# Differential attention and projections in one stage, router columns stationary, mixed weights as fill

**Profile.** How to read it: one execution, slowest core, us unless ns; L and a number is a source line. 1 busy time by engine, 2 the same in 40 slices (tenths; PEclk the granted TensorE clock), 3 DMA queues, 4 the chain that set the end, 5 groups by cost and what they waited for, 6 DMA issues and landing times. The chain is left out here.

```text
span 1471.4 us, 32096 instructions; the slowest of 8 cores (1432.2 to 1471.4 us)
## 1 busy us (share of the span) xinstructions
PE 1191.9 (81%) x11335; PEld 690.5 (47%) x11335; DVE 728.2 (49%) x1604; ACT 761.8 (52%) x1035; POOL 427.9 (29%) x468
## 2 busy tenths in 40 slices
PE   0899997999999969993999988987645999998500
PEld 0344443666666624442665545444422455666400
DVE  2476662556565661113415446678852333333288
ACT  2254445999999912222868888997201222222132
POOL 0244442111111101111002222443634355555210
PEclk9999998999999989996858898999866999999855
DMA  9566543566565537776446765755215578999697
GB/s 181 134 156 138 132 92 57 75 82 78 73 81 81 74 60 79 79 84 116 114 87 114 130 107 94 139 80 117 65 57 192 202 237 284 317 303 330 215 328 319
DMA packets 75535, 209.17 MB, mean 142 GB/s; under 512 B 12396, under 2 KB 19436, under 8 KB 67184
## 3 DMA queue, kind: packets, MB, share of 16 engines
q0 software_dynamic: 55936, 153.14, 51.3%
q1 hardware_dynamic: 19440, 53.91, 11.8%
HBM read 240.84 MB, written 84.41 MB: 221 GB/s over the span
## 5 line engine op out<-in xcount | busy, mean ns | idle before, releaser
L1262 ACT ACTIVATE s_PTf<-pair 128x1024 bf16<-128x1024 f32 (+1 forms) x288 | 273.4, 1001 | 65.7 <-PE pair L371 58.8
L352 ACT ACTIVATE s_PT<-pair 128x1024 bf16<-128x1024 f32 (+1 forms) x288 | 261.5, 1032 | 6.3 <-PE pair L371 5.8
L371 PE MATMUL pair<-s_QT,s_KT 64*128 64x256 bf16 (+1 forms) x2304 | 239.6, 286 | 26.7 <-ACT s_PTf L1262 9.6
L843 PE MATMUL bank<-s_V,s_PT 128*128 128x129 bf16 x2240 | 177.6, 222 | 5.8 <-DVE s_PT L362 5.7
L843 PEld LDWEIGHTS bank<-s_V,s_PT 128*128 128x128 bf16 x2240 | 128.2, 98 | 65.1 <-issue 64.5
L1514 PE MATMUL bank<-s_Vp,s_PTf 128*128 128x65 bf16 x2240 | 131.9, 207 | 16.1 <-DVE s_PTf L362 10.9
L1514 PEld LDWEIGHTS bank<-s_Vp,s_PTf 128*128 128x128 bf16 x2240 | 95.8, 105 | 87.2 <-issue 87.1
L371 PEld LDWEIGHTS pair<-s_QT,s_KT 64*128 64x128 bf16 x2304 | 76.3, 95 | 112.8 <-issue 76.7
L317 PE MATMUL bank<-s_Oflat,s_hT 128*128 128x512 bf16 x512 | 122.1, 383 | 0.0
L1305 DVE TENSOR_TENSOR s_Vp<-s_V,s_eb 128x1040 bf16<-128x1040 bf16 (+1 forms) x80 | 94.5, 1216 | 7.7 <-PEq L882 7.7
L1693 ACT ACTIVATE s_sg<-pair 128x288 f32<-128x288 f32 (+7 forms) x64 | 28.2, 444 | 124.3 <-PE pair L317 110.6
(11 more groups left out here) (289 smaller groups left out, 1944.8 us busy)
## 6 DMA issues: line engine op xcount, KB each, us to landing
s_Oflat<-xb SPq DMA_DIRECT2D x36, 512.0 KB, 5.4
wg_scratch<-wg POOLq DMA_DIRECT2D x64, 256.0 KB, 5.2
wu_scratch<-wu POOLq DMA_DIRECT2D x64, 256.0 KB, 5.2
wd_scratch<-wd POOLq DMA_DIRECT2D x64, 256.0 KB, 5.0
s_xT<-xT SPq DMA_DIRECT2D x16, 512.0 KB, 5.2
out<-s_xgT SPq DMA_DIRECT2D x16, 512.0 KB, 8.4
hm_scratch<-s_hmb SPq DMA_DIRECT2D x16, 256.0 KB, 2.3
s_wdb<-ys_scratch POOLq DMA_DIRECT2D x4, 1024.0 KB, 21.7
```

What stands on the lines that cost most here:

```text
L352: e.activation(out=PT[:, g % RING, :].rearrange("p (z n) -> p z n", z=2)[:, :, 0:n], in_=pairs[g % 2][:, :].rearrange("p (z n) -> p z n", ...
L371: mm = e.matmul(out=banks[2 * (g % 2) + z][:, k * 256:(k + 1) * 256 - q0], lhsT=KT[64 * z:64 * z + 64, kb // 8, st["d"], (kb % 8) * 128:(k ...
L843: mm = e.matmul(out=banks[4 + 2 * (u % 2) + z][:, q * 129:(q + 1) * 129], lhsT=PT[:, g % RING, at0:at0 + 128], rhs=V[:, st["kb"] + k, st[" ...
L1262: e.activation(out=PT[:, g % RINGF, :].rearrange("p (z n) -> p z n", z=2)[:, :, 0:n], in_=pairs[g % 2][:, :].rearrange("p (z n) -> p z n", ...
```

**Timings so far.**

- median of 3 runs: 1486.4 us
- profiled execution, its own time: 1473.06 us
- span of its slowest core (core 2): 1471.4 us
- spans of the 8 cores: 1432.2 to 1471.4 us
- PE, ACT, DVE, POOL busy: 81%, 52%, 49%, 29%

**Reference program.**

```python
h = rmsnorm(x, norm_attn_g)
q_d, k_d, v_d, q_f, k_f, v_f, f_logit = split(h @ w_in)      # 4 + 8 heads
# group A: differential attention, rotary, mask by chunks of 64
w = softmax(q1 @ k1.T * scale) - lam * softmax(q2 @ k2.T * scale)
o_d = rmsnorm(w @ v_d, diff_norm_g) * (1 - lam_init)
# group B: forgetting attention, causal
cum = cumsum(log_sigmoid(f_logit + b_forget))
o_f = softmax(q_f @ k_f.T * scale + cum[t] - cum[s]) @ v_f
x = x + concat(o_d, o_f) @ w_out
hm = rmsnorm(x, norm_ffn_g)
g_logits = hm @ wg_r + bg_r           # 4 groups
e_logits = hm @ we_r + be_r           # 16 experts: 20 router columns in all
# best group, two best experts in it, y = sum of combine * expert(hm)
x = x + y
return rmsnorm(x, norm_final_g)
```

**Patch.** The block of group B's projections is merged into that of differential attention: each engine runs on from one to the other, with waits for what they share (banks, tiles). The scratch of the projections lies in the PT ring. The order of the first projections changes a little. All these blocks get `no_gpsimd_drain=True`. The x part of the router's logits is done for pairs of token tiles, with the 20 columns stationary and 256 tokens streaming; the result (20 x 256) is copied and turned back by two small matmuls. In the planner the mixed-weight matmuls get a modelled wait for their transfer of 20 us, and router x work an urgency by its tile in place of the last rank. The norm is done in halves, w_out is fetched at other steps, and the first four token gathers are issued at the end of the stage rather than in the next.

```diff
@@ order_work
     for k in range(8):
-        job("PE", ("m", k), 0.5, [("m", k - 1)] * (k >= 1), 0.0)
+        job("PE", ("m", k), 0.5, [("m", k - 1)] if k else [("wot", 0)], -10.0)
+    job("SP", ("wo", 0), 0.1, [("m", 7)])
...
-        for k in range(4):
-            job("PE", ("x", p, k), 0.47, ([("x", p, k - 1)] if k else [("xt", p), ("m", 7)] + [("x", p - 1, 3)] * (p >= 1)), 100.0 + p)
-        job("DVE", ("keep_x", p), 0.25, [("x", p, 3)])
+        if p % 2 == 0:
+            n = p // 2
...
+            for k in range(8):
+                job("PE", ("x", n, k), 0.48, [("x", n, k - 1)] * (k >= 1) + [("xt", n, k // 4)] * (k % 4 == 0) + [("back", n - 1)] * (n >= 1 and k == 0), 2 * n + 0.2)
+            job("DVE", ("keep_g", n), 0.45, [("x", n, 7)] + [("keep_x", n - 1)] * (n >= 1))
+            job("PE", ("back", n), 0.7, [("keep_g", n)], 2 * n + 0.1)
...
-                ready[n] = max(done[a] + (6.0 if a[0] in ("xt", "home") else 0.12 if engine[a] != engine[n] else 0.0 if engine[a] == "PE" else 0.06)
+                ready[n] = max(done[a] + (20.0 if a[0] in ("wot", "wo") else 6.0 if a[0] in ("xt", "home") else 0.12 if engine[a] != engine[n] else 0.0 if engine[a] == "PE" else 0.06)
@@ differential attention, then projections, in one block
-                    with nc.Block() as block:
+                    with nc.Block(no_gpsimd_drain=True) as block:
...
                             e.wait_ge(wf_in[0], 64)
+                            e.wait_ge(s["powered"], NS)
                             for k in range(4):
                                 keys(k)
...
+                            e.wait_ge(s["evacuated"], NU)
                             e.wait_ge(wf_in[1], 64)
@@ forgetting attention
-                                e.wait_ge(s["powered"], 18 + 4 * c)
+                                e.wait_ge(s["powered"], 22 + 2 * c)
                                 e.dma_start(out=wo[:, c, :], in_=w_out[:, c, :]).then_inc(wo_in, 16)
...
-                            e.wait_ge(widx_ok, 1)
+                            e.wait_ge(index_ok, 1)
                             weight_rows(e, wgb_d, 0, wg0, w0_in[0])
                             weight_rows(e, wub_d, 0, wu0, w0_in[1])
+                            e.wait_ge(hm_out, 16 * 16)
+                            e.wait_ge(index_ok, 2)
+                            for t in range(4):
+                                token_rows(e, t)
...
-                            def route_x(p, k, bank):
-                                if k == 0:
-                                    e.wait_ge(xT_in[p % 2], 16 * (p // 2 + 1))
-                                for c in range(2 * k, 2 * k + 2):
-                                    mm = e.matmul(out=bank[:, 0:20], lhsT=xT[p % 2][:, c, :], rhs=grw[:, c, :], start=(c == 0), stop=(c == 7))
-                                if k == 3:
-                                    mm.then_inc(x_done, 1)
+                            def route_x(n, c, bank):
+                                if c % 4 == 0:
+                                    e.wait_ge(xT_in[c // 4], 16 * (n + 1))
+                                mm = e.matmul(out=bank[0:20, 0:256], lhsT=grw[:, c, :], rhs=xT[c // 4][:, c % 4, :], start=(c == 0), stop=(c == 7))
+                                if c % 4 == 3:
+                                    mm.then_inc(x_done, 1)
+
+                            def route_back(n, bank):
...
+                                for q in range(2):
+                                    mm = e.matmul(out=bank[:, 256 + 20 * q:276 + 20 * q], lhsT=GT[n % 2][0:20, 128 * q:128 * q + 128], rhs=idf[0:20, :],
+                                                  start=True, stop=True, skip_group_check=True)
+                                mm.then_inc(x_done, 1)
```

More of the change, by code:

```diff
@@ L114, in job @@
         engine[key], cost[key], urgent[key] = eng, us, urgency
-        needs[key] = [a for a in after if a in engine or a[0] in ("value", "evac", "place", "tell", "project", "norm", "logit", "exp", "score")]
+        needs[key] = [a for a in after if a in engine or a[0] in ("value", "evac", "place", "tell", "project", "norm", "logit", "exp", "score", "o")]
     first_of = {st["u"]: g for g, st in reversed(list(enumerate(steps)))}
@@ L137, in order_work @@
         home = [("score", 30 + 60 * (p // 2))] if p < 4 else [chunks[sum(len(weigh_chunks(i)) for _, i in units[:8 * (p // 4)]) - 1], ("score", last_of[8 * (p // 4) - 1])]
-        job("SP", ("xt", p), 0.5, [("x", p - 2, 3)] * (p >= 2))
         job("SP", ("home", p), 0.5, home)
-        for k in range(4):
-            job("PE", ("x", p, k), 0.47, ([("x", p, k - 1)] if k else [("xt", p), ("m", 7)] + [("x", p - 1, 3)] * (p >= 1)), 100.0 + p)
-        job("DVE", ("keep_x", p), 0.25, [("x", p, 3)])
+        if p % 2 == 0:
+            n = p // 2
+            for h in range(2):
+                job("SP", ("xt", n, h), 0.5, [("x", n - 1, 4 * h + 3)] * (n >= 1))
+            for k in range(8):
+                job("PE", ("x", n, k), 0.48, [("x", n, k - 1)] * (k >= 1) + [("xt", n, k // 4)] * (k % 4 == 0) + [("back", n - 1)] * (n >= 1 and k == 0), 2 * n + 0.2)
+            job("DVE", ("keep_g", n), 0.45, [("x", n, 7)] + [("keep_x", n - 1)] * (n >= 1))
+            job("PE", ("back", n), 0.7, [("keep_g", n)], 2 * n + 0.1)
+            job("DVE", ("keep_x", n), 0.25, [("back", n)])
         job("PE", ("o", p), 0.65, [("evac", a)] + [("o", p - 1)] * (p >= 1) + [("logit", p - 2)] * (p >= 2), p + 0.5)
@@ L174, in reader @@
             return ("add", p, key[2] // 4)
-        return {"m": ("keep_m", 0), "x": ("keep_x", p), "o": ("keep_o", p), "logit": ("take", p), "rank": ("place", p, 0),
+        return {"m": ("keep_m", 0), "x": ("keep_x", p), "back": ("keep_x", p), "o": ("keep_o", p), "logit": ("take", p), "rank": ("place", p, 0),
                 "tell": ("keep_table", p)}[kind]
@@ L221, in order_work @@
         else:
-            order[e].append(k + (bank.get(("place", k[1], 0) if k[0] == "place" else k),))
+            order[e].append(k + (bank.get(("place", k[1], 0) if k[0] == "place" else ("keep_x", k[1]) if k[0] == "keep_g" else k),))
         now[e] = done[k] = t + cost[k]
@@ L740, in build @@
                     units, steps, last_of = paired
-                    with nc.Block() as block:
+                    room = PT[:].rearrange("p r n -> p (r n)").bitcast(F32)
+                    temp = room[:, 0:160].rearrange("p (c n) -> p c n", c=8)
+                    zc = room[:, 160:416].rearrange("p (a b) -> p a b", a=32)
+                    zp = room[:, 416:928].rearrange("p (a b c) -> p a b c", a=8, b=8)
+                    gs = room[:, 928:960].rearrange("p (a b) -> p a b", a=4)
+                    cz = room[:, 960:1024].rearrange("p (a b) -> p a b", a=8)
+                    Fpos = room[:, 1024:1280].rearrange("p (a b) -> p a b", a=32)
+                    cq = room[:, 1280:1344].rearrange("p (a b) -> p a b", a=8)
+                    wK, wV, wQ = wKf, wVf, wQf
+                    k_done = sem(at, "k_done")
+                    k_kept = sem(at, "k_kept")
+                    v_done = sem(at, "v_done")
+                    v_kept = sem(at, "v_kept")
+                    gate_exp = sem(at, "gate_exp")
+                    dve_step = sem(at, "dve_step")
+                    summed = sem(at, "summed")
+                    ref_ok = sem(at, "ref_ok")
+                    eb_ok = sem(at, "eb_ok")
+                    act_jobs = []
+                    for blk in range(8):
+                        act_jobs += [("V", blk, tt) for tt in range(4)]
+                        if blk % 2 == 0:
+                            act_jobs += [("Q", blk, d) for d in range(4)]
+                    act_no = {j: k for k, j in enumerate(act_jobs)}
+                    with nc.Block(no_gpsimd_drain=True) as block:
                         @block.sync
@@ L760, in _ @@
                                     fetch_wf(k // 5)
+                            for k in range(44):
+                                e.wait_ge(k_done, 32 * k // 44 + 1)
+                                turn_weights(e, 88 + k)
                         @block.scalar
@@ L765, in _ @@
                             attn_act(e, s, PT, steps)
+                            ztf = zt[:].rearrange("p a b -> p (a b)")
+                            e.activation(out=ztf, in_=ztf, func=AF.Exp, scale=-1.0).then_inc(gate_exp, 1)
+                            e.wait_ge(gate_exp, 1)
+                            e.activation(out=ztf, in_=ztf, func=AF.Ln, bias=1.0).then_inc(gate_exp, 1)
+                            ebf = eb[:].rearrange("p a b c -> p (a b c)")
+                            e.wait_ge(s["valued"], NS)
+                            for k, (kind, blk, a) in enumerate(act_jobs):
+                                if k == 30:
+                                    e.wait_ge(eb_ok, 1)
+                                    e.activation(out=ebf, in_=ebf, func=AF.Exp)
+                                e.wait_ge(v_done, k + 1)
```

(115 more changed lines are left out.)

164 lines of the change are left out of this document (42 added, 122 removed).

**After the run.** New time over old: 0.961, so faster.

The changed kernel takes 1427.01 us (median of 4 runs, 1416.35 to 1519.77) against 1483.26 us before (now 4 runs, 1476.93 to 1535.84). The ratio is 0.961, 95% interval 0.9514 to 0.9707. The comparisons, and the times of the experiments, leave out executions in which one die's four cores were slowed, and where a profile has such a die its stage medians are those of the other die ("four cores").

A forecast was written before the change was run, and what follows sets the result against it. TensorE was taken to bound projections, ScalarE's exponentials and TensorE both nearly full in attention. Terms 8, 14, 11, 5, 4 and 2 sum to 44 us; 42 off 1486.4 gives 1444, lowered to 1440 us, range 1412 to 1468.

The forecast's parts named there:

- Merging differential attention and the projections: Between differential attention and the projections behind it: one stage removes nearly all of TensorE's 8.58 us idle, 8 us.
- Mixed weights as fill: Head of forgetting attention: mixed-weight matmuls held back as fill let the scores go on during 15.40 us of idling, 14 us.
- The stretch at clock 0.50: From 735 to 775 us: without idle gap and thin router matmuls the clock returns, 40 us become about 29; least sure.
- Router work out of the tail: Stage's tail: leftover router work of 1.84 and 3.58 us moves forward into the attention, some fill also cheaper, 5 us.
- Early gathers: Before the first expert's transposes: token gather issued ahead of the stage's end removes part of the 11.72 us wait, 4 us.
- No emptying of GpSimd's queues: Stage ends: leaving out the emptying of GpSimd's queues saves 2 us.
- The experts give back a few us: Expert stage behind: unchanged, with its weight and result transfers, may give back a few us, so 44 us become 42.
- The way to the slow side: Forgetting attention: 256-column router matmuls delay exponentials, clock falls to 0.50 elsewhere for longer, giving 1518 us; chance of slower 0.04.

**Why the prediction was right in the whole, and where its steps missed.**

The forecast was 1440 us, 1412 to 1468, faster by over 2% with a chance of 0.72. Measured were 1427.01 us, a ratio of 0.961 (0.9514 to 0.9707). The sum of the steps was 44 us; the stages of the two profiles, core by core, show 21.6 + 30.9 + 4.1 = 56.6 us before the experts.

The main cause: forgetting attention became 31 us shorter (393.3 to 362.4 us, median of the cores), because its opening gap of 15.40 us closed and its time at the low clock, counted with that gap, fell from 122 to 40 us a core; and the way from differential attention to its first score became 21.6 us shorter. Of the single parts, put alone into the kernel before, the router part took 21.1 us off forgetting attention and the mixed weights as fill 15.1 us; together with all else they bring 31. With the mixed weights first again and the router's matmuls thin again, but all else as changed, the kernel still took only 0.9773 of the time before (0.9638 to 0.9908), against 0.961. So these two carry about half of the gain; the rest lies mainly in the way between the two attentions.

Point by point:

- **Merging differential attention and the projections, 8 us from an idle gap of 8.58 us.** Right in mechanism, mis-sized. With the queues still emptied, merging took 14.4 us off (162.0 to 147.6). The step counted the gap alone, and left out what hung on it: the 32 matmuls behind it ran in 8.74 us at a granted clock of 0.80 and now take 7.07 us at 1.00, and a second wait of TensorE in the projections, 3.90 us for VectorE's sums, is gone in the new order. 8.58 + 1.67 + 3.90 = 14.15 us.
- **Mixed weights as fill, 14 us from the wait of 15.40 us.** Right. The wait is 1.53 us now; with these matmuls put first again forgetting attention took 13.3 us more, and made fill in the kernel before they took 15.1 us off.
- **The stretch at clock 0.50, 11 us.** Right that the thin 20-column matmuls are in its cause, wrong that it needs the gap ahead of it, and mis-sized. With the gap put back alone, 21.52 us long, the clock was 1.00 in every row from 700 to 760 us. With the thin matmuls put back alone, the low-clock time rose from 40 to 96 us a core, with full 0.50 over 20 us in which TensorE was busy 20.00 us. With the router part alone in the kernel before, it fell from 122 to 45 us, gap and all. What it is worth in time is less sure: forgetting attention took 5.6 us more with the thin matmuls put back, 8.1 us more with the gap open as well, and 21.1 us less with the whole router part in the kernel before, where placing and norm changed too. The term of 11 us was taken from 40 us of one core and lies between these. The Trainium skill ("TensorE: Matmul & The Clock Gate", What's actually happening) says that the clock gate is set by how busy the array has been recently. The trace agrees for idle time: the clock was 0.50 while TensorE was busy 0.93 of 16 us. Busy time as the profile counts it does not tell the rest: TensorE was busy 20.00 us of 20.00 and was granted 0.50.
- **Router work out of the tail, 5 us.** Missed. On the slowest core sixteen records of the new matmuls stand at 998 us and take 3.63 us, where eight and sixteen old ones took 1.84 and 3.58 us. In both kernels the router work of four token tiles lies behind the last exponential, 11.2 us of it before and 7.4 us after, and from that exponential to the last projection it takes 46.5 and 46.7 us (medians). Placing by tile did not take the last tiles' work forward.
- **Early gathers, 4 us.** Right: the last projection to the first expert's transposes went from 32.8 to 28.7 us, the wait at its end from 11.72 to 5.13 us. It holds only together with the next point: with the queues emptied this stretch took 37.1 us.
- **No emptying of GpSimd's queues, 2 us.** Mis-sized, as a sum of larger parts of both signs: it saved 7.2 us at the head of forgetting attention and 8.4 us behind it, and forgetting attention itself lost 10.4 us. The net of 5.2 us is too small for the kernel times to confirm (with the emptying 0.9711 of the time before, 0.9525 to 0.9897; without it 0.961). The cause of the 10.4 us stays open; they go with 6 us more idle time of TensorE and 11 us more at the low clock.
- **The experts give back a few us.** On the median core they do not (353.7 and 352.5 us). The slowest core needed 374.0 us for them, which is why its end moved by 50.5 us and not by 56. What sets that core's share was not tried.
- **The way to the slow side,** wide router matmuls that delay the exponentials and a clock that falls elsewhere, did not come: ScalarE was busy 19.62 of 20 us with such matmuls in between, at clock 1.00.

The time ended 13 us under the forecast and within the range. Nearly all of that is the way between the two attentions: 21.6 us where the gap was forecast at 8. Within forgetting attention the forecast was 14 + 11 + 5 = 30 us and 30.9 were measured, but that is partly luck: 5 of them did not come, 10.4 were lost without the emptying, and which other part of the change made up for it no run took apart.

**What to carry to other kernels.**

Look for low-clock time on every core, not on the slowest alone, and look beside it for what TensorE was fed; count the part in which it was idle by itself. Where a fully busy stretch is granted 0.50, thin streams in it are a suspect that a wide orientation can test. Do not price such a stretch by its length: here 56 us more of low clock cost 5.6 us, while the gap of 21.52 us cost 13.3. An idle gap costs its own length and also the slower run of the work behind it (here 1.67 us). Work that waits for a transfer should not stand first in a fixed order. And a stage end that empties a queue turns an early transfer into a late one, so the two are changed together.

**What the runs showed of the hardware that was not expected.**

- The granted clock of TensorE was 0.50 over 40 us in which it was busy all the time, with 52 records (26 matmuls) of 20 fp32 columns in them. In the kernel after, with 256 columns streaming in the router's matmuls, the clock was 1.00, although TensorE was less busy (18.85 us of 20). With the columns alone turned back, 20 us at 0.50 and fully busy were there again.
- A record of a matmul of 20 fp32 columns had a median duration of 266 ns and its load of 128x128 of 192 ns, 256 of each. The new one of 256 columns had 379 ns, and its load of 128x20 took 98 ns, 128 of each. The Trainium skill ("TensorE: Matmul & The Clock Gate", LDWEIGHTS) says that a load's time goes with its columns; the rows agree in the direction, but a sixth of the columns took half of the time.
- In 20 us without any matmul the clock was 0.51; the stretch of 24 us behind these was granted 0.91 on average, and the next 1.00. After an idle stretch of 3.16 us the next 8 us had 0.59.
- Forgetting attention ran 10.4 us longer on the median core when GpSimd's queues were not emptied ahead of it, though its instructions were the same.
